# The end of the last query tile: two output halves instead of four head quarters, and where the final norm's statistic and products run

**Trace summary.** The page is one execution under the profiler, slowest core; times in us unless marked ns, Lnnn a source line. Parts: engine busy times, 40 slices in busy tenths (PEclk is TensorE's granted clock), DMA queues, the critical chain, the costliest instruction groups (busy, mean ns, idle before and its releaser), DMA issues.

```text
span 766.8 us, 13598 instructions; the slowest of 8 cores (764.4 to 766.8 us)
## 1 busy us (share of the span) xinstructions
PE 724.5 (94%) x4202; PEld 350.2 (46%) x4280; DVE 447.4 (58%) x713; ACT 373.5 (49%) x653; POOL 184.2 (24%) x287
## 2 busy tenths in 40 slices
PE   2789999999999999999999999999999999999993
PEld 1534454444445555555444444444444444444441
DVE  3456526999953555555332123257777777777764
ACT  2456244756776333333121111166765676657762
POOL 2134010201312444433222111221212122121212
PEclk9899999999999999999999999999999999999997
DMA  8884556000000455512798371253344443433432
GB/s 167 199 261 60 86 96 96 1 1 1 0 1 1 69 98 83 84 28 93 207 280 127 64 110 32 48 114 60 77 90 84 76 107 81 96 79 86 99 62 83
DMA packets 73477, 66.86 MB, mean 87 GB/s; under 512 B 59440, under 2 KB 59952, under 8 KB 73408
## 3 DMA queue, kind: packets, MB, share of 16 engines
q1 hardware_dynamic: 66144, 43.02, 22.3%
q0 software_dynamic: 7264, 22.98, 19.1%
HBM read 66.47 MB, written 8.39 MB: 98 GB/s over the span
## 4 chain that ended last, share of the span: by engine, by line
PE 89%; DVE 4%; DMA 3%; issue 2%; ACT 1%; POOL 0%; DVEq 0%; SPq 0%; POOLq 0%; ACTq 0%
PE ps L151 89%; DVE HT L177 3%; DMA WBG<-wbg 1%; DMA XS<-xa 1%; DMA X<-xb 0%; ACT SQ L157 0%; ACT PTG L157 0%; ACT JUNK L157 0%; DVE SA L166 0%; ACT HT L161 0%; ACT VB L157 0%; DVE PTG L166 0%; ACT TGB L157 0%; DVEq L140 0%; ACT ORAW L161 0%
## 5 line engine op out<-in xcount | busy, mean ns | idle before, releaser
L151 PE MATMUL ps<-HT,WUG 128*128 128x512 bf16 (+1 forms) x624 | 129.3, 357 | 0.8
L157 ACT ACTIVATE PTG<-ps 128x1024 bf16<-128x1024 f32 x96 | 96.6, 1023 | 2.1 <-PE ps L151 2.0
L151 PEld LDWEIGHTS ps<-HT,WUG 128*128 128x128 bf16 x640 | 61.0, 98 | 54.4
L151 PE MATMUL ps<-HT,WBG 128*128 128x512 bf16 (+1 forms) x313 | 72.9, 382 | 6.8 <-DVE HT L177 6.2
L166 DVE TENSOR_TENSOR X<-ps,X 128x512 f32<-128x512 f32 x38 | 26.0, 691 | 88.9 <-PE ps L151 72.5
L157 ACT ACTIVATE JUNK<-X 128x1024 bf16<-128x1024 f32 (+1 forms) x20 | 20.3, 1014 | 104.3 <-DVE X L166 104.2
L151 PE MATMUL ps<-WO0A,YA 128*128 128x512 bf16 x283 | 67.1, 379 | 0.3
L151 PE MATMUL ps<-WO0B,YB 128*128 128x512 bf16 x282 | 67.1, 379 | 0.3
L166 POOL TENSOR_TENSOR M<-M,UC 128x512 f32<-128x512 f32 (+1 forms) x40 | 46.2, 1156 | 82.1 <-DVE M L177 68.1
L151 PE MATMUL ps<-HT,WP 128*128 128x512 bf16 (+1 forms) x314 | 63.6, 359 | 0.3
L173 POOL TENSOR_SCALAR ST<-ST 128x1 f32<-128x1 f32 x53 | 15.3, 288 | 202.3 <-ACT JUNK L157 201.1
(11 more groups left out here) (114 smaller groups left out, 1068.4 us busy)
## 6 DMA issues: line engine op xcount, KB each, us to landing
X<-xp SPq DMA_DIRECT2D x18, 512.0 KB, 8.4
XS<-xa SPq DMA_DIRECT2D x16, 512.0 KB, 7.6
out<-OB SPq DMA_DIRECT2D x15, 512.0 KB, 2.7
WUG<-wug POOLq DMA_DIRECT2D x8, 512.0 KB, 7.3
WBG<-wbg POOLq DMA_DIRECT2D x8, 256.0 KB, 7.8
WXT<-wxt POOLq DMA_DIRECT2D x4, 512.0 KB, 14.9
WV<-wv POOLq DMA_DIRECT2D x4, 512.0 KB, 6.5
WO0A<-wo POOLq DMA_DIRECT2D x4, 512.0 KB, 11.5
```

The costliest lines, as they stand in the source:

```text
L151: self.op('pe', lambda e: e.matmul(out, lhsT, rhs, start=start, stop=stop), reads, writes, signal)
L157: self.op('act', lambda e: e.activation(out=out, in_=in_, func=func, **kw), reads, writes)
```

**Old kernel.**

| what | value |
|---|---|
| time, median of 3 runs | 768.77 us (768.03 to 769.06) |
| profiled execution | 768.59 us, span of its slowest core 766.8 us |
| spans of the 8 cores | 764.4 to 766.8 us |
| TensorE busy in the span | 724.5 us (94%) |
| last matmul ends | about 757.15 us |
| square of output half 1, its sum read out | from 758.48 us, 0.63 us; from 759.02 us, 0.19 us |
| product of half 1 with the norm's weights, VectorE | from 758.23 us, 0.69 us |
| last two stores issued | from 763.07 us, over 0.81 us |

**Computes.**

```
y   = windowed_gqa(q, k, v, sink) * silu(gate)   # 16 heads of 64
x   = x + y @ w_out_1                             # 1024 x 1024
out = x * rsqrt(mean(x * x) + 1e-6) * final_norm
```

**Change tried.** The third and the last quarter of the heads are transposed and copied as one set of four blocks. The products go by output half: half 0 with the first four blocks, then the transposes, half 1 with the first four blocks, then half 0 and half 1 with the last four. In `b_end` GpSimd keeps only the statistic; its product of half 0 with the weights goes to VectorE, as one instruction with the factor, and the scaling of half 1 goes from VectorE to ScalarE. The normalization of tile 16 (`mid`) comes before VectorE's product of half 1.

```diff
-    def b_out_last(g):
+    def b_out_last(nb, c0, c1):
...
-        for nb, (p, pk) in enumerate(ps_last):
-            for c in range(2 * g, 2 * g + 2):
-                S.mm(p[:, :], HT1[1][:, c, :], W1[f'o{nb}'][:, c, :], c == 0, c == 7, [f'ytl{g}', f'w1o{nb}_{c // 4}'], [pk])
+        p, pk = ps_last[nb]
+        for c in range(c0, c1):
+            S.mm(p[:, :], HT1[1][:, c, :], W1[f'o{nb}'][:, c, :], c == 0, c == 7, [f'ytl{c // 2}', f'w1o{nb}_{c // 4}'], [pk])
...
         S.ts('pool', st, st, 1.0 / D, EPS, ALU.mult, ALU.add, [stk], [stk])
-        S.tt('pool', TGB[0][:], ob[:, 0:512], GF[:, 0:512], ALU.mult, ['obl0', 'gf'], ['tgb0'])
+        mid()
         S.tt('dve', TGB[1][:], ob[:, 512:1024], GF[:, 512:1024], ALU.mult, ['obl1', 'gf'], ['tgb1'])
-        mid()
         S.ts('pool', st, s2, 1.0 / D, st, ALU.mult, ALU.add, [stk, s2k], [stk])
         S.tt('pool', st, st, MHALF[:, 0:1], ALU.pow, [stk, 'mhalf'], [stk])
         rows = slice(15 * 128, 16 * 128)
-        S.act(TGB[0][:], TGB[0][:], AF.Copy, ['tgb0', stk], ['tgb0'], scale=st)
+        S.stt(TGB[0][:], ob[:, 0:512], st, GF[:, 0:512], ALU.mult, ALU.mult, ['obl0', stk, 'gf'], ['tgb0'])
         S.dma('sp', out[rows, 0:512], TGB[0][:], reads=['tgb0'], writes=['out17'], sem='out1')
-        S.ts('dve', TGB[1][:], TGB[1][:], st, None, ALU.mult, None, ['tgb1', stk], ['tgb1'])
+        S.act(TGB[1][:], TGB[1][:], AF.Copy, ['tgb1', stk], ['tgb1'], scale=st)
         S.dma('sp', out[rows, 512:1024], TGB[1][:], reads=['tgb1'], writes=['out17b'], sem='outb')
...
-            b_out_last(0)
-            b_out_last(1)
-            b_ytr_last(2, 1)
-            b_out_last(2)
-            b_ytr_last(3, 1)
+            b_out_last(0, 0, 4)
+            b_ytr_last(2, 2)
+            b_out_last(1, 0, 4)
             b_fst(Tq - 1)
-            b_out_last(3)
+            b_out_last(0, 4, 8)
+            b_out_last(1, 4, 8)
```

**After the run.** The kernel needs nearly the same time, 0.28% less.

The changed kernel takes 766.3 us (median of 13 executions), the kernel before 768.49 us (median of 13, the first three of which gave the 768.77 us above). The ratio is 0.9972, 95% interval 0.9963 to 0.998: 2.15 us less.

A forecast was written before the change was run, and what follows sets the result against it. The prediction took the final norm's factor, delayed by GpSimd's product, to bound the end, with VectorE the next limit. The last scaling ends 2.7 us sooner, less 0.1 us for stores' crowding: 766.1 us, range 765.1 to 767.2.

The forecast's parts named there:

- GpSimd's product is taken out of the way, 2.0 to 2.2 us: Final norm of the last tile: GpSimd's 2.19 us product of half 0 no longer precedes the factor, saving 2.0 to 2.2 us.
- TensorE's new order of transposes and products gives less: Last tile's end on TensorE: last matmul about 0.45 us sooner, half 0 1 us, half 1's sum of squares 758.4, not 759.2.
- a bank that VectorE has yet to clear: Merged transposes get the bank of tile 16's second half; TensorE waits after four products until about 753.3 us.
- The factor of the norm 0.9 us after that sum, and then VectorE as the other limit: Final norm: sum at 758.4, factor about 759.3; VectorE's last product ends near 760.2, ScalarE's scaling near 760.3 us.
- The sum: End of the last scaling: near 760.3 us against 763.0, 2.7 us sooner, with 0.1 us allowed for the stores' crowding.
- the strongest way to the other side: GpSimd's small operations held under VectorE's until 759.5, stores queued behind tile 16's: about 1.2 us left, 767.6 us; within 0.2%: 0.11.
- Tile 16's store crowds the last two, 0.1 us: Stores at the end: tile 16's store moves ahead but stays closer to the last ones, costing 0.1 us.

**Why the prediction was right, and where its sum was off.**

The forecast was 766.1 us (765.1 to 767.2), and the kernel takes 766.3 us, a ratio of 0.9972 (0.9963 to 0.998). The main cause is that GpSimd no longer makes a product of 128x512 ahead of the factor of the final norm, on which the last two stores wait. Before, the sum of squares of half 1 had been read out at 759.21 us, but GpSimd was in that product from 759.05 to 761.24, and the factor was there only at 762.19. With the product put back into the changed kernel as its only difference, the stretch from the last tile's first output product to the issue of its stores (the tail) grew from 9.24 to 10.48 us. That is 1.24 us of the 2.19 us that the change takes from the tail (from 11.43 to 9.24 us, within 0.01 us on every core). That forecast and result lie only 0.2 us apart is in part luck: a gain of about 2.6 us was forecast and 2.15 us came, but the kernel before, which stood at 768.77 us in three executions, takes 768.49 us in thirteen.

Point by point:

- *GpSimd's product is taken out of the way, 2.0 to 2.2 us.* The mechanism was right and the term too large. The changed norm alone, on the old order of products, shortened the tail by 1.18 us (11.44 to 10.26 us on most cores, ratio 0.998), because a part of the 2.19 us was no work of the product: it waited for VectorE, and this wait passed on to the small operation that then stood in its place. The forecast had set a mean of 1.16 us beside the 2.19; that mean mixes two shapes, and GpSimd's other products of 128x512 with an f32 result take 1.27 us in the kernel before (behind the first bar: us in total, mean ns of one):

```profile
L166 POOL TENSOR_TENSOR M<-M,UC 128x512 f32<-128x512 f32 x32 | 40.5, 1265 | 73.3 <-DVE M L177 62.5 <-ACT TG L157 10.8
L166 POOL TENSOR_TENSOR M<-M,UC 128x256 f32<-128x256 f32 x8 | 5.8, 720 | 8.8 <-DVE M L177 5.6 <-ACT TG L157 3.2
```

- *TensorE's new order of transposes and products gives less.* Right. Alone it shortened the tail by 0.79 us. The forecast that the four merged transposes get a bank that VectorE has yet to clear with an add, so that TensorE stands still, shows in the trace as 0.70 us of idle time ended by that add. The last matmul ends 0.62 us sooner in relation to the first output product (0.45 forecast), and half 0's add starts 1.05 us sooner (1 us forecast), so that the second sum of squares is read out 1.0 us earlier (0.8 forecast).
- *The factor of the norm 0.9 us after that sum, and then VectorE as the other limit.* This is the step that failed. By the forecast the factor is there before VectorE has done its adds, tile 16's normalization and the product of half 1, so that VectorE's own work sets the end. But the factor came 1.74 us after the readout (758.49 to 760.23). VectorE had finished all that lay ahead of its last product at 759.40 and then waited 0.93 us for the factor; ScalarE waited 1.84 us. GpSimd remained the limit, with two statistics and a power instead of a product. Its first statistic took 1.07 us, where tile 16's took 0.19, because VectorE's normalization of tile 16 ran beside it, and the second could only follow. With that normalization left out, the operation fell to 0.68 us, held now by the next product of 0.69 us, the second took 0.26 us instead of 0.44, the factor came 1.17 us after the readout, and the tail was 8.68 us instead of 9.24. Of the 0.84 us by which the factor came too late after the readout, 0.57 went with this hold; the other 0.27 us were mis-sized, since the second statistic, the power and the gaps before them take 1.17 us even when nothing holds them.
- *The sum.* Forecast was that the last scaling ends 2.7 us sooner; the tail got 2.19 us shorter. The 0.5 us between them is the size of the 0.55 us that came back when tile 16's normalization was left out. The range held the time. A hold of GpSimd's small operations by VectorE had been named as the strongest way to the other side, at 767.6 us, and it came, at a lower price: the hold was put to last until 759.5 us and the last two stores to queue behind tile 16's; on the same clock the second statistic ended at 759.25, and the stores did not queue.
- *Tile 16's store crowds the last two, 0.1 us.* It doesn't. From the first issue of the two to the end of the span it takes 3.64 us after and 3.73 us before.

What holds GpSimd is, by the traces, not that VectorE is busy, but what it reads. During the residual adds, which take one operand from PSUM and one from SBUF, GpSimd's small statistic took 0.19 us (at 757.18 us in the kernel before, while the adds ran from 756.83 to 758.12):

```profile
757.18 0.19 POOL L173 TENSOR_SCALAR ST<-ST 128x1 f32<-128x1 f32 x1 [5.45 <-ACT JUNK L157]
```

Beside VectorE's operations with two operands in SBUF it ended 0.04 to 0.06 us after these in the kernels traced, in four of them at 758.85 after 758.80 with the change, 759.31 after 759.26 with the changed norm alone, 757.49 after 757.44 without tile 16's normalization, and in the kernel before 758.96 after 758.92. Earlier stages of the kernel before show both sides too. Beside an add of VectorE that takes both operands from TA, in SBUF, the statistic took 1.95 us and ended 0.04 us after it; and beside an add from PSUM a GpSimd product of 128x512 took 1.12 us, the mean of its group (bf16 result):

```profile
197.74 2.58 DVE L166 TENSOR_TENSOR TB<-TA 128x2317 f32<-128x2317 f32 x1
198.41 1.95 POOL L173 TENSOR_SCALAR ST<-ST 128x1 f32<-128x1 f32 x1 [0.37 <-ACT JUNK L157]
...
577.38 0.68 DVE L166 TENSOR_TENSOR OB<-ps,X 128x512 f32<-128x512 f32 x1
577.67 1.12 POOL L166 TENSOR_TENSOR YB<-ORAW,SG 128x512 bf16<-128x512 f32 x1 [5.94 <-DVE ORAW L166]
```

No run moved an operand and left all else as it was, so this rests on such rows.

The Trainium skill says this on its page "SBUF — State Buffer", section "Who interferes with whom": a VectorE instruction with two SBUF inputs contends with a GpSimd instruction that reads SBUF, and one with at most one SBUF input, outside VectorE's 2-port modes, does not. The traces agree on both. Of the 2-port modes the page adds that whoever issues first has the shared ports for the whole instruction and the other is fully blocked; the rows here, of VectorE operations with two SBUF inputs, look alike. GpSimd's product ended 1.13 us after VectorE's operation in the kernel before, and 1.12 us in the kernel with the product put back, which is most of the 1.27 us that such a product takes with no VectorE operation beside it.

What stays open is the interplay of the two parts: alone they give 1.97 us, together 2.19. The traces suggest an answer, which no run tests. With the old end of the norm the new order of products moved the tail by 0.79 us, and VectorE's residual adds ended 0.79 us sooner (5.69 us after the first output product instead of 6.48). With the changed norm, tile 16's normalization stands right behind these adds. In the old order of products it began 0.13 us after them (at 6.61 us), and tile 16's factor had come only 0.18 us before; in the new order that factor was there 0.66 us before, and the normalization began at 5.61 us, 1.00 us sooner. The tail moved by 1.02 us there. Of the norm's 1.40 us on the new order of products (10.64 to 9.24 us), the product accounts for 1.24; the remaining 0.16 us come from the new order on VectorE and the exchange of the two scalings, and weren't separated by a run either.

**What to carry to other kernels.**

When a slow engine makes the one value that the end waits for, give it nothing else there, and look also at what its neighbour runs at that moment: half a microsecond of the gain was lost beside a normalization of another tile on VectorE (0.55 us came back when it was left out; no run put it elsewhere). A duration read from a row may hold a wait: take an operation at the length that it has alone, and ask what else the wait will fall on when the operation is gone. Where the end is a fixed chain, measure it from an event shared by both kernels; here it repeats within 0.02 us on all cores of a kernel, while their whole spans differ by 2.4 us before and 2.8 us after.

**What the runs showed of the hardware that was not expected.**

An operation of GpSimd on one value per partition is held to the end of VectorE's operation like one on 512: it took 1.07 us beside a VectorE operation of 1.27 us, 0.68 us beside one of 0.69 us, 1.95 us beside one of 2.58 us, and 0.19 us beside adds from PSUM. VectorE paid nothing for it in the last tile's norm: its operation of 1,024 columns took 1.27 or 1.28 us in all of the kernels that have it there, and the product of half 1 took 0.68 or 0.69 us. But there VectorE had begun first. Where GpSimd had, VectorE paid: in an earlier stage of the kernel before its product of 128x512 took 1.15 us instead of 0.69, with a GpSimd product under way that had begun 0.52 us sooner.

```profile
515.41 0.69 DVE L166 TENSOR_TENSOR ORAW<-ORAW,DEN 128x512 f32<-128x512 f32 x1
516.24 1.12 POOL L166 TENSOR_TENSOR YB<-ORAW,SG 128x512 bf16<-128x512 f32 x1 [5.63 <-DVE ORAW L166]
516.76 1.15 DVE L166 TENSOR_TENSOR ORAW<-ORAW,DEN 128x512 f32<-128x512 f32 x1
```
